# Loading w_out for the last two tiles in eight row blocks, in a decoder layer with differential attention, sparse attention and a product-key expert layer

## What was changed

w_out for tiles 2 and 3 is held as eight row blocks of 128 x 1024 (512 KB each). Four lie over the queries and keys of differential attention, two over its values, and two over the queries of sparse attention. The first six are loaded once the differential attention of the group is through, the last two once the last scores have been read. The output projection takes eight steps in place of four, each with two row blocks for both halves of the columns, that is four products of 128x128 by 128x512. The tail of the group has 14 steps for 9, the whole group 63 for 58, and PLACES gives units 7 to 13 eight places each, where units 7, 8, 9, 12 and 13 had seven. The second norm's outputs and g_fin get other memory, and g_fin is loaded after the last second norm.

```diff
-        wo = {0: at(132, KD, D), 2: at(36, KD, D)}
+        wo0 = at(132, KD, D)
+        wo2 = [at(k, D) for k in (40, 44, 48, 52, 68, 72, 56, 60)]
...
-        hx = [at(164, 1, D), at(168, 1, D), at(68, GT, D)]
+        hx = [at(164, D), at(168, D), at(76, D), at(80, D)]
...
-        g_fin = at(76, D)
+        g_fin = at(20, D)
...
-        POST = [9, 13, 9]
+        POST = [9, 13, 14]
...
-                  2: [SEVEN, SEVEN, SEVEN, SEVEN, EIGHT, EIGHT, SEVEN, SEVEN]}
+                  2: [SEVEN, EIGHT, EIGHT, EIGHT, EIGHT, EIGHT, EIGHT, EIGHT]}
...
-            events.append((where[(2, attention_steps(2) - 1)], OUTPUT, 0))
+            diffs = GT * DH
+            events.append((where[(2, diffs - 1 + LATE[2][OUT])], WO_DIFF, 0))
+            events.append((where[(2, attention_steps(2) - 1 - LATE[2][OUT] + LATE[2][SOFTMAX])], WO_NQ, 0))
...
+                elif kind == WO_DIFF:
+                    sy.wait_ge(s_mx, ends[1] + diffs)
+                    for r in range(4):
+                        load(wo2[r], wo_d[:, r, :], s_wo2_diff)
+                    for r in (4, 5):
+                        load(wo2[r], wo_d[:, r, :], s_wo2_dv)
                 else:
-                    sy.wait_ge(s_mx, ends[2])
-                    load(wo[2], wo_d, s_wo[2])
-                    load(g_fin, A["final_norm_g"].partition_broadcast(P), s_gfin)
+                    sy.wait_ge(s_sm, NMAPS)
+                    for r in (6, 7):
+                        load(wo2[r], wo_d[:, r, :], s_wo2_nq)
+            sy.wait_ge(s_hx, NT)
+            load(g_fin, A["final_norm_g"].partition_broadcast(P), s_gfin)
...
# ScalarE, the tail of the group
-                    if s in (4, 6):
-                        square_tile(GROUPS[g][s // 2 - 2])
-                    elif s in (6, 8):
-                        pass
-                    if s in (7, 8):
+                    if s in (7, 11):
+                        square_tile(GROUPS[g][(s - 7) // 4])
+                    elif s in (10, 13):
                         for c in range(2):
-                            hx_columns(g, s - 7, c)
+                            hx_columns(g, (s - 10) // 3, c)
...
# TensorE
+            def out_part(a, k):
+
+                for c in range(2):
+                    if a and k == 0:
+                        pe.wait_ge(s_x2, 2 * GROUPS[2][0] + c + 1)
+                    ins = mm(ps[6 + c][:, :], mixT[2][:, k, a * P:(a + 1) * P], wo2[k][:, c * 512:(c + 1) * 512],
+                             start=k == 0, stop=k == KD - 1)
+                    if k == KD - 1:
+                        ins.then_inc(s_wo_ps, 1)
...
-                    if 2 <= s < 6:
-                        a, c = divmod(s - 2, 2)
-                        t = GROUPS[g][a]
+                    if 2 <= s < 10:
+                        a, pair = divmod(s - 2, 4)
                         if s == 2:
                             pe.wait_ge(s_mixT, 2 * GROUPS[g][-1] + 2)
-                            pe.wait_ge(s_wo[g], 16)
-                        if a == 1:
-                            pe.wait_ge(s_x2, 2 * GROUPS[g][0] + c + 1)
-                        out_product(g, a, c)
-                    elif s in (7, 8):
-                        a = s - 7
+                            pe.wait_ge(s_wo2_diff, 64)
+                        elif s == 4:
+                            pe.wait_ge(s_wo2_dv, 32)
+                        elif s == 5:
+                            pe.wait_ge(s_wo2_nq, 32)
+                        for k in (2 * pair, 2 * pair + 1):
+                            out_part(a, k)
+                    elif s in (10, 13):
+                        a = (s - 10) // 3
...
# VectorE
-                    if 3 <= s < 7:
-                        add_out(GROUPS[g][(s - 3) // 2], (s - 3) % 2)
-                    if s in (5, 7):
-                        norm_tile(g, (s - 5) // 2)
+                    if s in (6, 10):
+                        for c in range(2):
+                            add_out(GROUPS[g][(s - 6) // 4], c)
+                    elif s in (8, 12):
+                        norm_tile(g, (s - 8) // 4)
```

More of the change, by code:

```diff
@@ L256, in build_layer @@
         s_wb = [sem(f"s_wb{b}") for b in range(3)]
-        s_wo = [sem(f"s_wo{g}") for g in range(NG)]
+        s_wo0 = sem("s_wo0")
+        s_wo2_diff, s_wo2_dv, s_wo2_nq = sem("s_wo2_diff"), sem("s_wo2_dv"), sem("s_wo2_nq")
         s_chunk = [sem(f"s_chunk{b}") for b in range(3)]
@@ L519, in _ @@
             sy.wait_ge(s_hid_ps, 1)
-            load(wo[0], wo_d, s_wo[0])
+            load(wo0, wo_d, s_wo0)
             load_head(0)
@@ L530, in load_chunk @@
                 load(wo_chunk[k % 3], wo_d[:, k, :], s_chunk[k % 3])
-            BIAS, HEAD, CHUNK, OUTPUT = range(4)
+            BIAS, HEAD, CHUNK, WO_DIFF, WO_NQ = range(5)
             events = [(-1, BIAS, 0), (-1, BIAS, 1)]
@@ L974, in turn_mix_half, with out_product @@
                 ins.then_inc(s_mixT_ps, 1)
-            def out_product(g, a, c):
+            def out_product(c):
                 for k in range(KD):
-                    ins = mm(ps[6 + c][:, :], mixT[g][:, k, a * P:(a + 1) * P], wo[g][:, k, c * 512:(c + 1) * 512],
+                    ins = mm(ps[6 + c][:, :], mixT[0][:, k, 0:P], wo0[:, k, c * 512:(c + 1) * 512],
                              start=k == 0, stop=k == KD - 1)
                 ins.then_inc(s_wo_ps, 1)
+            def out_part(a, k):
[6 more added lines that the diff above has]
+                        ins.then_inc(s_wo_ps, 1)
             def chunk_product(k):
@@ L996, in turn_hx_half @@
                 for b in range(4):
-                    ins = transpose(ps[4 + c][:, b * P:(b + 1) * P], hx[g][:, a, (4 * c + b) * P:(4 * c + b + 1) * P],
-                                    ident)
+                    ins = transpose(ps[4 + c][:, b * P:(b + 1) * P],
+                                    hx[GROUPS[g][a]][:, (4 * c + b) * P:(4 * c + b + 1) * P], ident)
                 ins.then_inc(s_hxT_ps, 1)
@@ L1070, in step @@
                             pe.wait_ge(s_mixT, 2)
-                            pe.wait_ge(s_wo[0], 16)
-                        out_product(0, 0, s - 1)
+                            pe.wait_ge(s_wo0, 16)
+                        out_product(s - 1)
                     elif s == 5:
@@ L1400, in norm_tile @@
                 link(v.reciprocal(rstd[:, 16 + t % 2:17 + t % 2], stat[:, 24 + t % 2:25 + t % 2]))
-                v.scalar_tensor_tensor(hx[g][:, a, :], x[:, t, :], rstd[:, 16 + t % 2:17 + t % 2], g_ffn,
+                v.scalar_tensor_tensor(hx[t], x[:, t, :], rstd[:, 16 + t % 2:17 + t % 2], g_ffn,
                                        ALU.mult, ALU.mult).then_inc(s_hx, 1)
@@ L1456, in _ @@
             weigh = Steps(dve, s_wc)
-            def hx_of(t):
-                return hx[GROUP_OF[t]][:, t - GROUPS[GROUP_OF[t]][0], :]
             def dot(n, slot, t, j):
@@ L1463, in dot @@
                 r = u_ring[:, j % RING, :]
-                v.tensor_tensor_reduce(r, r, hx_of(t), 1.0, 0.0, ALU.mult, ALU.add,
+                v.tensor_tensor_reduce(r, r, hx[t], 1.0, 0.0, ALU.mult, ALU.add,
                                        hdot[:, slot % 2, j:j + 1]).then_inc(s_dot, 1)
```

## The program it belongs to

```python
h = rms_norm(x, norm_mix_g)                       # x: 512 x 1024, float32
dq, dk, dv, nq, kc, vc, ks, vs, kw, vw, ng = split(h @ w_in)
o_diff = diff_attention(dq, dk, dv, ...)          # 4 heads, values 128 wide
o_nsa  = nsa_attention(nq, kc, vc, ks, vs, kw, vw, ng, ...)   # 8 heads, 64 wide
x = x + concatenate([o_diff, o_nsa]) @ w_out      # w_out: 1024 x 1024
h = rms_norm(x, norm_ffn_g)
# product-key experts, for each token and each of 8 heads:
q = h @ w_q;  s = q . sub_keys                    # two lists of 128 scores
e, cv = top 16 of the 256 sums of the two top-16 lists
x = x + sum_k softmax(cv)[k] * gelu(h . u[e_k]) * v[e_k]      # u, v: 16384 x 1024
out = rms_norm(x, final_norm_g)
```

## Where the time went without the edit

| | |
|---|---|
| median of three runs | 1824.53 us (1821.33 to 1826.34) |
| the profiled execution: its own time, its span | 1814.38 us, 1812.6 us |
| busy share of the span: TensorE, VectorE, ScalarE, GpSimd | 77%, 70%, 18%, 62% |
| gathers of u and v | 147456 packets, 536.94 MB, 77.3% of 16 DMA engines |
| other DMA | 24420 packets, 72.40 MB, 10.9% |
| load of w_out for one group of tiles | 4096 KB |

### Its profile

One profiled execution on the slowest core, in us unless ns is written; L12 is line 12 of the kernel. 1 busy time (PEld: TensorE's weight loads), 2 busy tenths in 40 slices (PEclk: granted clock), 3 DMA queues, 4 the chain that ended last, 5 costly groups with the idle time before them and its releaser, 6 DMA issues.

```text
span 1812.6 us, 17347 instructions
## 1 busy us (share of the span) xinstructions
PE 1392.1 (77%) x4200; PEld 726.4 (40%) x4200; DVE 1262.7 (70%) x3058; ACT 319.9 (18%) x956; POOL 1132.0 (62%) x1036
## 2 busy tenths in 40 slices
PE   7999956787778889899798575767676667686666
PEld 3466744444344545455444232323232323232222
DVE  1102329898678898988849777777777678777763
ACT  3002312131122223332202111111111111111002
POOL 0000016687777567677747777777777677777773
PEclk9999876898999899999899788988888888888888
DMA  7523029899999999999998999999999999999997
GB/s 263 176 72 149 1 78 395 299 375 381 409 409 409 370 335 382 392 351 370 400 399 314 374 376 376 382 369 401 388 403 395 344 364 410 389 397 368 353 388 263
DMA packets 171977, 610.41 MB, mean 337 GB/s; under 512 B 19767, under 2 KB 30135, under 8 KB 167268
## 3 DMA queue, kind: packets, MB, share of 16 engines
q0 software_dynamic: 147456, 536.94, 77.3%
q1 hardware_dynamic: 24420, 72.40, 10.9%
HBM read 606.61 MB, written 6.06 MB: 338 GB/s over the span
## 4 chain that ended last, share of the span: by engine, by line
DVE 31%; PE 29%; DMA 18%; issue 16%; POOL 4%; ACT 1%; DVEq 1%; POOLq 0%; SPq 0%; ACTq 0%
DMA arena<-in_peer_v,eidx 13%; PE bank L1120 10%; DVE arena L1464 10%; PE bank L876 6%; DVE arena L1470 5%; POOL arena L592 4%; DMA arena<-in_peer_u,eidx 3%; PE bank L979 3%; PE bank L874 2%; PE bank L1019 2%; DMA arena<-in_w_out 2%; PE bank L928 1%; DVE arena L1308 1%; DVE arena L1251 1%; PE bank L966 1%
## 5 line engine op out<-in xcount | busy, mean ns | idle before, releaser
L1120 PE MATMUL bank<-arena 128*128 128x512 f32 x1536 | 845.4, 694 | 325.2 <-DMA arena<-in_peer_v,eidx 211.1
L592 POOL DMA_INDIRECT arena<-in_peer_u,eidx x512 | 554.6, 1083 | 456.4 <-DVE eidx L1366 261.5
L1464 DVE CUSTOM_DVE_ANT_0 arena<-arena 128x1024 f32<-128x1024 f32 x512 | 620.1, 1226 | 171.1 <-DMA arena<-in_peer_u,eidx 151.5
L592 POOL DMA_INDIRECT arena<-in_peer_v,eidx x512 | 576.0, 1125 | 206.9 <-issue 139.4
L1120 PEld LDWEIGHTS bank<-arena 128*128 128x128 f32 x1536 | 315.5, 219 | 745.5 <-issue 627.1
L646 ACT ACTIVATE arena<-bank 128x512 f32<-128x512 f32 (+6 forms) x174 | 75.4, 441 | 762.8 <-PE bank L1031 221.8
L1470 DVE SCALAR_TENSOR_TENSOR arena<-arena,wgt 128x1024 f32<-128x1024 f32 x128 | 164.5, 1285 | 26.1 <-DMA arena<-in_peer_v,eidx 24.8
L1019 PEld LDWEIGHTS bank<-arena 128*128 128x128 f32 x768 | 130.4, 217 | 81.3 <-issue 60.4
L1019 PE MATMUL bank<-arena 128*128 128x128 f32 (+1 forms) x768 | 149.3, 341 | 14.7 <-DMA arena<-in_peer_sub_keys 13.2
L808 ACT ACTIVATE arena<-arena,wgt 128x128 f32<-128x128 f32 x384 | 115.7, 387 | 21.6 <-DVE wgt L1490 21.6
L876 PE MATMUL bank<-arena 128*128 128x512 f32 x256 | 110.4, 593 | 1.1 <-ACT arena L668 1.1
(11 more groups left out here) (138 smaller groups left out, 926.8 us busy)
## 6 DMA issues: line engine op xcount, KB each, us to landing
arena<-in_peer_w_q SPq DMA_DIRECT2D x24, 1024.0 KB, 8.1
arena<-in_w_in SPq DMA_DIRECT2D x10, 1024.0 KB, 5.1
arena<-in_w_out SPq DMA_DIRECT2D x2, 4096.0 KB, 22.2
arena<-in_peer_u,eidx POOLq DMA_INDIRECT x512, 7.1
arena<-in_peer_v,eidx POOLq DMA_INDIRECT x512, 7.0
arena<-in_w_out SPq DMA_DIRECT2D x8, 512.0 KB, 9.1
bias_copies<-bias_rows SPq DMA_DIRECT2D x1, 3840.0 KB
arena<-in_peer_sub_keys SPq DMA_DIRECT2D x24, 128.0 KB, 9.7
```

The costliest lines, as they stand in the source:

```text
L592: g.indirect_dma_start(ring[:, j % RING, :], None, table, bass.IndirectOffsetOnAxis(eidx[:, slot, j:j + 1], 0)).then_inc(sems[j % RING], 16)
L1120: ins = mm(ps[c][:, :], diag[:, pe_rows(j), :], v_ring[:, j % RING, c * 512:(c + 1) * 512], start=j == 0, stop=j == TOPK - 2)
L1464: v.tensor_tensor_reduce(r, r, hx_of(t), 1.0, 0.0, ALU.mult, ALU.add, hdot[:, slot % 2, j:j + 1]).then_inc(s_dot, 1)
```

## Timing with the edit

Run time went down by 0.56%.

| | before | after |
|---|---|---|
| median of nine runs | 1823.12 us (1818.72 to 1830.18) | 1813.95 us (1805.90 to 1821.05) |
| ratio of the times | 1 | 0.9944, 95% interval 0.9918 to 0.9970 |
| profiled execution: its own time, its span | 1814.38 us, 1812.6 us | 1811.30 us, 1809.3 us |
| loads of w_out | 2 of 4096 KB, 8 of 512 KB | 1 of 4096 KB, 16 of 512 KB |

The kernel is faster by 0.56%, 10.2 us at the ratio.

What follows compares the result with a forecast made beforehand. Expert gathers filling the DMA engines were taken to set the pace, with one hole at 940 to 960 us. Gains of 5 us (hole) and 4 us (bytes), less 2 us (eighth steps), gave -7 us: 1817.5 us, within 1807 to 1827.

Steps and rivals of the forecast that it cites:

- What bounds the kernel there: Output projection of tiles 2 and 3: expert gathers of earlier tiles set the pace, DMA engines full at 407 GB/s, 920-940 us.
- Closing the hole by the split: DMA share 0.78 at 940-960 us, then 0.97; eight product steps across units 12 and 13 stop TensorE falling behind, gaining 5 us.
- Bytes in the room of units 7 to 9: 3 MB of w_out move to units 7 to 8, about 660-740 us; half of their 7.7 us used, gaining 4 us.
- An eighth step in units 7, 8, 9 and 12: An eighth step of attention work in each of these units, where busy engines have little room, costs about 2 us.
- The prediction's way to a slower kernel: Eighth steps cost five times 2 us, not given back; loads queue behind 3 MB; hole half closed: about 1832 us; slower 0.14.
- The load on the chain: Chain at 940-960 us goes through the 4 MB load, 28.29 us to landing, then four product blocks; no separate gain.

## Looking back

### Why the prediction was right in its time and wrong in its parts

The main cause of the gain is that 3 of the 4 MB of w_out no longer cross the stretch in which the gathers already fill the DMA engines; they are loaded from 647 us on, and the last 1 MB still at 851 us. With the early load alone, the products left in four blocks, the kernel took 0.9962 of the time before (0.9939 to 0.9984). With the split and the denser places alone, that is eight product steps and up to eight steps of attention and projection to a unit, the load left late, it took 1.0008 (0.9986 to 1.0030). With both it took 0.9944 (0.9918 to 0.9970). Between late and early load lie 6.9 us with four steps and 11.7 us with eight (9.3 us by a second measurement of the change, 0.9957). 3 MB take 7.7 us at 407 GB/s. The 6.9 us hold one thing more: before, 512 KB of g_fin, the weights of the last norm, crossed the same stretch, 1.3 us at that rate, and the kernels with the early load fetch it after the last second norm. Unit 12 shows the cost most plainly: it took 51.1 us with the eight blocks loaded at 855 us, 42.7 and 40.2 us in two profiles of the change, and 40.2 us with the same steps and no load.

**What bounds the kernel there.** The prediction said that the expert gathers set the pace while the output projection runs, and that they fill the DMA engines, at 407 GB/s from 920 to 940 us. Right, and that should have led to the largest term: each byte that leaves such a stretch is worth its time. With the eight blocks loaded at 855 us, gathers took 18.7 us from issue to landing (median, 860 to 925 us), and 10.7 us in the change (850 to 912 us). Before, they took 19.4 us between 885 and 912 us. The Trainium skill, in "DMA: Bandwidth & Descriptors", section "Queues, rings and completion order", says that each DMA engine takes turns between the queues that have work for it, packet by packet; these landing times agree with that, though they do not show the single packets.

**Closing the hole by the split, 5 us.** The prediction took the dip of the DMA share to 0.78 at 940 us for the loss, and the split of the four product blocks for its cure. It set 2 us for denser attention against it, so the two were to earn 3 us, and this step failed: together they brought nothing measurable. With the load late the time was 1.0008 of the one before, where w_out was not loaded at all it was 0.9952 with and without them, and with the load early 0.9944 and 0.9957 with them and 0.9962 without. With the early load and no split, a dip to 0.84 and 0.93 was still there, and the kernel was faster nevertheless. In its own stage the split is worth about what was forecast: with the early load and the attention steps at the places of before up to unit 11, units 12 and 13 took 99.8 us with four product steps and 95.5 us with eight. That is 4.3 us from one profile each, where two profiles of the change differ by 2.1 us. In that kernel a dip of the DMA share to 0.89, from 920 to 940 us, stayed. In the change units 12 and 13 took 92.1 and 90.0 us and the hole is gone, but there three attention steps had also left these units.

**Bytes in the room of units 7 to 9, 4 us.** The mechanism was right and its size too small: the prediction gave half of 7.7 us, for 3 MB, and the move from late to early brought 6.9, 9.3 and 11.7 us. The early load cost nothing that the runs can resolve, which is about 5 us. Without any load the kernel took 0.9952 (0.9926 to 0.9979) with eight steps, no less than the change, and 0.9952 (0.9927 to 0.9978) with four, against 0.9962 with the early load. These two kernels gather other rows from unit 16 on; up to unit 15 they were no quicker either, with 442.5 us for units 7 to 15 against 437.0 and 436.5, and 433.9 against 430.6. With four steps, units 7 to 11 took 246.5 us with the early load and 246.5 us with none, while the DMA engines moved 384 and 372 GB/s from 600 to 860 us; 12 GB/s over 260 us are the 3.1 MB.

**An eighth step in units 7, 8, 9 and 12, 2 us.** Mis-sized by far. Units 7 to 11 took 246.3 to 246.5 us in three kernels that keep the places of before there, and 257.8 to 261.4 us in four profiles of kernels with the change's: 11 to 15 us. Against the profile of before itself, with 252.4 us, it is 5 to 9 us. Unit 7 took 56.2 or 56.3 us with seven places and 58.4 to 58.7 with eight, unit 9 46.8 or 46.9 and 49.8. About half of the 11 us lies in units 10 and 11, which have eight places in every kernel but carry attention steps from three further on: 47.6 and 47.9 us in the same three kernels, 51.4 or 51.5 and 49.7 in the change. Since the early load left units 7 to 11 as long as they were, the DMA engines don't set the pace there; VectorE and TensorE, each over 0.85 busy from 600 to 860 us, most likely do, so that a step costs its time. That they do is argued and not shown. The prediction's way to a slower kernel rested on such a cost, five steps at 2 us, and the stage shows it. Part of it is three attention steps that left units 12 and 13, and they gave back less there: with the split in both, these units took 95.5 us with the three steps and 92.1 or 90.0 without. By these stage times the cost in units 7 to 11 is why the split with its denser places shows nothing. With the 14 tail steps given ten and nine places in units 12 and 13 instead, units 7 to 11 were back at 246.3 us and the kernel took 0.9937 (0.9911 to 0.9963), against 0.9957 (0.9937 to 0.9976) for the change on the same chip; the two intervals overlap.

**The load on the chain.** The prediction saw 28.29 us of load at the head of the chain and gave its removal no term of its own. In the trace before, TensorE's first of the four product blocks began at 911.01 us, 2.71 us late for the load, and took 8.80 us where the next took 6.87: its slowest matmul took 1057 ns and the median 592. The granted clock was 0.80 of full speed from 900 to 920 us, after TensorE had waited 6.00 us before 900.91 us. These are the stretch (us; busy PE, PEld, DVE, ACT, POOL; clock; DMA share; GB/s) and the products' line (smallest, median and largest ns).

```profile
900.00:920.00 20.00, 15.17 (x29) 6.58 (x30) 9.37 (x23) 2.79 (x11) 10.51 (x11) 0.80 1.03 409
```

```profile
L979 PE MATMUL bank<-arena x64: 592/592/1057, 911.0 to 950.2; 128*128 128x512 f32 x64
```

So part of that stretch ran at 1.2 and not 2.4 GHz. With the load early and the same four blocks, no matmul of them took over 595 ns. The Trainium skill names the two clocks and idleness as the cause of the lower one, in "TensorE: Matmul & The Clock Gate", Part 1; the rows agree. The clock is a matter of 2 us here and the wait of another 2.7. The main cause doesn't rest on either: with eight product steps no product waited for w_out, with the load at 855 us as little as with the early one, and 9.3 to 11.7 us lay between the two.

**The sum.** 1817.5 us was forecast and 1813.95 measured, 7 us of gain against 10.2. The sum came near in part by luck, because its errors cancel: 3 us for the split less its denser places, where nothing could be measured, and 4 us for the bytes, where 7 to 12 lay.

**What stays open.** Time won up to unit 15 does not reach the end one for one. The early load with four steps ended unit 15 at 1036.4 us, earlier than the change (1044.5 and 1042.3 us in two profiles), and has the longer median, 1817.22 us against 1813.95 and 1813.69. Units 16 to 31, which have the same work in both, took 742.6 us in its profile and 726.1 and 733.6 us in the two of the change. From 1050 to 1300 us the DMA engines moved 363 GB/s in it and 377 and 375 in those two, at shares of 0.97, 0.99 and 0.99. The runs of one kernel are spread over 11 to 24 us, and the profile of before is 8.7 us below its median, with units 7 to 11 at 252.4 us, where the same program up to there took 246.5 us in another profile. Whether the later units give time back for a reason, or the profiles scatter, no run here tells. The split's own worth at the end isn't resolved either: 0.9962 with the early load and four steps, 0.9937 with eight at the same attention places, with overlapping intervals and on two chips.

### What to carry to other kernels

In this kernel, where gathers fill the DMA engines, a bulk load cost about its bytes divided by the bandwidth, even when nothing waited for it; look for an earlier stretch that is bound by the compute engines and put the load there, in pieces, as soon as each piece of memory comes free. A dip in the DMA share is the visible loss, but a stretch at full share may hold the larger one: ask which of its bytes have to move there. Work shifted to make room costs time where its engine sets the pace: here 11 us in units 7 to 11 for less than 6 us in units 12 and 13. It belongs into the units that wait for DMA.

### What the runs showed of the hardware

A load of 4 MB sent beside the gathers didn't raise the rate, 410 GB/s from 860 to 925 us against 409 from 850 to 912 us in the change; it took its share from them, and their landing time rose from 10.7 to 18.7 us. And some stretches repeat far more closely than others: unit 7 came to 56.2 or 56.3 us in four profiles and to 58.4 to 58.7 in four others, a spread of 0.5%. Units 16 to 31 varied by 7.5 us between two profiles of one kernel, 1%, and units 7 to 11 by 5.9 us, 2.4%, between two profiles of kernels that are the same up to there. No run tells why.
